# Constant products on TensorE in the waits of a mixture-of-experts stage, and a last block in smaller pieces

## What was changed

PE gets products of a constant with itself or with other constants, whose results nobody reads: two of 512 columns ahead of the wait for the mask, one ahead of the first gather, one behind it, and in every batch eight of 128 columns between the two halves of the down products. DVE signals the mask one operation earlier. The last token block's second half is split into two pieces of 256 columns (products, sigmoid, multiply, add, square). Its first half is multiplied by the gain ahead of the norm, and ACT applies the norm's scale to it while DVE scales the second half. One load signals another semaphore than before.

```diff
+        LAST_PIECES = ((0, 512), (512, 768), (768, 1024))
...
-                    sp.wait_ge(S("out_ready"), 2 * t + hf + 1)
+                    if t and hf == 0:
+                        sp.wait_ge(S("final_scaled"), 1)
+                    else:
+                        sp.wait_ge(S("out_ready"), 2 * t + hf + (1 - t))
...
             m.then_inc(S("x1_moved"), 1)
+            def keep_busy(bank, count):
+                for _ in range(count):
+                    mm(ps[:, bank, 0:P], C("ones"), C("ones"), start=True, stop=True)
+            def keep_busier(bank, count):
+                for _ in range(count):
+                    mm(ps[:, bank], C("ones"), c_all[:, 0:512], start=True, stop=True)
+            keep_busier(7, 2)
             pe.wait_ge(S("mask_ready"), 1)
...
             pe.wait_ge(S("h2_ready"), NT)
+            keep_busier(5, 1)
             pe.wait_ge(S("sel_ready"), 1)
             gather(0, 0)
+            keep_busier(5, 1)
...
                         for f in range(F // P):
+                            if f:
+                                keep_busy(6, 8)
                             pe.wait_ge(S(f"dn_landed{q}{f}"), 32 * (trip + 1))
...
-                order = [(j, hf) for j in range(WPG_PIECES) for hf in range(2)]
                 if t:
-                    order.sort(key=lambda x: x[1])
+                    order = [(j, 2 * piece[0] // D, *piece) for piece in LAST_PIECES for j in range(WPG_PIECES)]
...
-                open_half(0)
-                if t == NT - 1:
-                    square_half(0)
-                open_half(1)
+                for i in range(len(pieces)):
+                    open_piece(i)
+                    if t and i < 2:
+                        square_piece(i)
                 do(A(stat_a[:, 24:25], eps[:, 0:1], ACT.Sqrt))
...
+            a.wait_ge(S("rstd_ready"), 5)
+            copy(x1[:, 1, 0:512], gate[:, 0, 0:512], scale=stat[:, 11:12]).then_inc(S("final_scaled"), 1)
...
+            do(tt(ex, rmask, comb, ALU.add), "mask_ready")
             do(tt(stat[:, 20:22], m2, m1, ALU.subtract), "route_second")
-            do(tt(ex, rmask, comb, ALU.add), "mask_ready")
...
+                    if t and i == 0:
+                        do(tt(gate[:, 0, 0:512], x1[:, 1, 0:512], gfin[:, 0:512], ALU.mult))
...
-                for hf in range(2):
+                for hf in range(t, 2):
                     cols = slice(hf * 512, (hf + 1) * 512)
                     stt(x1[:, t, cols], x1[:, t, cols], stat[:, 10 + t:11 + t], gfin[:, cols], ALU.mult, ALU.mult)\
                         .then_inc(S("out_ready"), 1)
```

More of the change, by code:

```diff
@@ L347, in S, with ssq_of, gate_bank @@
             return sems[name]
+        def ssq_of(t, i):
+            at = 26 if i == 2 else 20 + 2 * t + i
+            return stat_a[:, at:at + 1]
+        def gate_bank(t, lo):
+            return 0 if t and lo == 768 else 2 * t + lo // 512
+        LAST_PIECES = ((0, 512), (512, 768), (768, 1024))
         GATE_MMS = 2 * KD * len(PRODUCTS)
@@ L429, in _ @@
             sp.wait_ge(S("ya_out"), NT)
-            sp.dma_start(neg_sb, neg).then_inc(S("ld_neg"), 16)
+            sp.dma_start(neg_sb, neg).then_inc(S("ld_crw"), 16)
             load_down(0, 0, 1, True, (2,))
@@ L1028, in _ @@
                 pe.wait_ge(S("h3T_low"), 2 * t + 2)
-                order = [(j, hf) for j in range(WPG_PIECES) for hf in range(2)]
                 if t:
-                    order.sort(key=lambda x: x[1])
-                for j, hf in order:
+                    order = [(j, 2 * piece[0] // D, *piece) for piece in LAST_PIECES for j in range(WPG_PIECES)]
+                else:
+                    order = [(j, hf, hf * 512, (hf + 1) * 512) for j in range(WPG_PIECES) for hf in range(2)]
+                for j, hf, lo, hi in order:
+                    if (t, j, lo) == (1, 0, 768):
+                        pe.wait_ge(S("gate_ready"), 1)
                     name, value = wpg_low(j)
@@ L1038, in _ @@
                         for wp, hp in PRODUCTS:
-                            m = mm(ps[:, 2 * t + hf], h3T_parts[hp][:, k, t * P:(t + 1) * P], w[wp][:, kk, hf * 512:(hf + 1) * 512],
+                            m = mm(ps[:, gate_bank(t, lo), lo - hf * 512:hi - hf * 512], h3T_parts[hp][:, k, t * P:(t + 1) * P],
+                                   w[wp][:, kk, lo:hi],
                                    start=k + wp + hp == 0, stop=k == KD - 1 and hp == 1)
@@ L1335, in _, with open_piece, square_piece @@
             for t in range(NT):
-                def open_half(hf):
-                    a.wait_ge(S("gate_out"), 2 * t + hf + 1)
+                pieces = LAST_PIECES if t else ((0, 512), (512, 1024))
+                def open_piece(i):
+                    lo, hi = pieces[i]
+                    at = 2 * t * 512 + lo
+                    a.wait_ge(S("gate_out"), 2 * t + i + 1)
                     a.wait_ge(S("rstd_ready"), 3 + t)
-                    A(gate[:, t, hf * 512:(hf + 1) * 512], ps[:, 2 * t + hf], ACT.Sigmoid, scale=stat[:, 8 + t:9 + t]).then_inc(
+                    A(gate[:, t, lo:hi], ps[:, gate_bank(t, lo), at % 512:at % 512 + hi - lo], ACT.Sigmoid, scale=stat[:, 8 + t:9 + t]).then_inc(
                         S("gate_ready"), 1)
[L1342 to L1345, removed]
+                def square_piece(i):
+                    cols = slice(*pieces[i])
+                    a.wait_ge(S("x3_ready"), 2 * t + i + 1)
+                    A(junk[:, cols], x1[:, t, cols], ACT.Square, accum_out=ssq_of(t, i))\
                         .then_inc(S("half_ssq"), 1)
-                open_half(0)
-                if t == NT - 1:
-                    square_half(0)
-                open_half(1)
+                for i in range(len(pieces)):
+                    open_piece(i)
+                    if t and i < 2:
+                        square_piece(i)
                 do(A(stat_a[:, 24:25], eps[:, 0:1], ACT.Sqrt))
-                if t < NT - 1:
-                    square_half(0)
-                square_half(1)
+                if t:
+                    square_piece(2)
+                else:
+                    square_piece(0)
+                    square_piece(1)
                 a.wait_ge(S("ssq_ready"), t + 1)
@@ L1581, in _ @@
                 low_part(n)
-            v.wait_ge(S("ld_neg"), 16)
+            v.wait_ge(S("ld_crw"), 32)
             def score(n):
@@ L1774, in _ @@
             for t in range(NT):
-                for hf in range(2):
[L1776 to L1782, removed]
+                pieces = LAST_PIECES if t else ((0, 512), (512, 1024))
+                for i, (lo, hi) in enumerate(pieces):
+                    at = 2 * t * 512 + lo
+                    v.wait_ge(S("gate_ready"), 2 * t + i + 1)
+                    do(tt(gate[:, t, lo:hi], gate[:, t, lo:hi], ps[:, 4 + at // 512, at % 512:at % 512 + hi - lo], ALU.mult))
+                    do(tt(x1[:, t, lo:hi], x1[:, t, lo:hi], gate[:, t, lo:hi], ALU.add), "x3_ready")
+                    if t and i == 0:
+                        do(tt(gate[:, 0, 0:512], x1[:, 1, 0:512], gfin[:, 0:512], ALU.mult))
+                    if t and i == 1:
+                        v.wait_ge(S("half_ssq"), 4)
+                        do(tt(ssq_of(1, 1), ssq_of(1, 0), ssq_of(1, 1), ALU.add))
+                v.wait_ge(S("half_ssq"), 5 if t else 2)
+                do(tt(stat_a[:, 28 + t:29 + t], ssq_of(t, t), ssq_of(t, 2 if t else 1), ALU.add), "ssq_ready")
                 v.wait_ge(S("rms_ready"), 6 + t)
-                do(N.reciprocal(stat[:, 10 + t:11 + t], stat_a[:, 10 + t:11 + t]))
-                for hf in range(2):
+                do(N.reciprocal(stat[:, 10 + t:11 + t], stat_a[:, 10 + t:11 + t]), "rstd_ready" if t else None)
+                for hf in range(t, 2):
                     cols = slice(hf * 512, (hf + 1) * 512)
```

## The computation

```python
def hierarchical_moe(h, w_router_group, w_router_expert, w_exp_gate, w_exp_up, w_exp_down):
    grp_w, grp_idx = lax.top_k(softmax(ht @ w_router_group), 1)
    sel = take_along_axis(exp_logits, grp_idx[:, :, None], axis=1)[:, 0]
    top_v, top_i = lax.top_k(sel, TOP_K_EXPERT)
    ...                                     # combine: weight of each token for each expert
    for g in range(N_EXPERT_GROUPS):
        hg = einsum('td,edf->tef', ht, w_exp_gate[g])
        hu = einsum('td,edf->tef', ht, w_exp_up[g])
        y = y + einsum('tef,efd->td', silu(hg) * hu * combine[:, g, :, None], w_exp_down[g])
x = x + hierarchical_moe(rmsnorm(x, norm_moe), ...)
ple_gate = sigmoid(rmsnorm(x, norm_ple) @ w_ple_gate)
x = x + ple_gate * (p @ w_ple_proj)
return rmsnorm(x, norm_final)
```

## Baseline

| | |
|---|---|
| time, median of 3 (lowest to highest) | 657.44 us (657.27 to 657.83) |
| the profiled execution: its time, its span | 656.19 us, 654.4 us |
| PE busy, weight load busy | 596.6 us (91%), 451.8 us (69%) |
| DVE, ACT, POOL busy | 268.6, 225.5, 103.3 us |
| mean granted clock of PE | 0.984 of full speed |

### One profiled run, no edit

How to read it: one execution, slowest core, us unless ns; L and a number is a source line. 1 busy time by engine, 2 the same in 40 slices (tenths; PEclk the granted TensorE clock), 3 DMA queues, 4 the chain that set the end, 5 groups by cost and what they waited for, 6 DMA issues and landing times.

```text
span 654.4 us, 9853 instructions
## 1 busy us (share of the span) xinstructions
PE 596.6 (91%) x4082; PEld 451.8 (69%) x4082; DVE 268.6 (41%) x434; ACT 225.5 (34%) x342; POOL 103.3 (16%) x81
## 2 busy tenths in 40 slices
PE   6999999999999999999999999799999997776895
PEld 5887789789889999988888987444434432322474
DVE  4259862643524544367652464511111111010273
ACT  2522324223202434445556643521212202101484
POOL 1000061150305100014547810000000000000000
PEclk9999999999999999999999999899999999897998
DMA  8533110010033857836251989989999999999901
GB/s 312 226 119 139 66 64 2 7 58 1 2 129 102 304 182 285 290 160 234 89 194 65 383 346 373 383 350 423 421 420 424 422 420 422 424 420 421 415 11 64
DMA packets 23076, 156.57 MB, mean 239 GB/s; under 512 B 2688, under 2 KB 2816, under 8 KB 4608
## 3 DMA queue, kind: packets, MB, share of 16 engines
q1 hardware_dynamic: 23040, 156.06, 60.6%
HBM read 155.00 MB, written 1.05 MB: 238 GB/s over the span
## 4 chain that ended last, share of the span: by engine, by line
PE 60%; SPq 16%; DVE 9%; DMA 6%; POOL 4%; issue 3%; ACT 2%; DVEq 0%; ACTq 0%
SPq L412 10%; PE ps L523 7%; SPq L420 5%; PE ps L785 5%; PE ps L819 5%; PE ps L776 4%; DMA mem_high<-wd 4%; PE ps L505 4%; PE ps L590 4%; PE ps L1039 3%; PE ps L905 3%; PE ps L965 3%; PE ps L672 3%; PE ps L656 3%; PE ps L942 2%
## 5 line engine op out<-in xcount | busy, mean ns | idle before, releaser
L1052 ACT ACTIVATE mem_low<-ps 128x512 f32<-128x512 f32 (+1 forms) x94 | 52.4, 587 | 147.6 <-PE ps L656 36.8
L1386 POOL TENSOR_TENSOR part<-mem_low,part 128x512 fp32r<-128x512 f32 x40 | 56.0, 1400 | 135.3 <-ACT part L1052 133.0
L965 PE MATMUL ps<-mem_low,mem_high 128*32 128x512 f32 x512 | 66.2, 645 | 10.2 <-DMA mem_low<-wgu 9.5
L819 PE MATMUL ps<-part 128*128 128x256 f32 x384 | 50.6, 287 | 0.8 <-ACT mem_high L1052 0.8
L819 PEld LDWEIGHTS ps<-part 128*128 128x128 f32 x384 | 47.3, 191 | 1.1 <-issue 1.0
L942 PEld LDWEIGHTS ps<-mem_high 128*128 128x128 f32 x264 | 32.4, 196 | 22.3 <-issue 22.3
L965 PEld LDWEIGHTS ps<-mem_low,mem_high 128*32 128x32 f32 x512 | 14.5, 113 | 46.6 <-issue 34.0
L1052 ACT ACTIVATE part<-mem_low 128x2048 fp32r<-128x2048 f32 x22 | 41.9, 1905 | 13.4 <-DMA mem_low<-stream 8.9
L1052 ACT ACTIVATE mem_high<-ps 128x512 f32<-128x512 f32 (+2 forms) x41 | 21.0, 512 | 73.7 <-PE ps L994 32.3
L1379 POOL TENSOR_TENSOR mem_low<-mem_low,mem_high 128x512 f32<-128x512 f32 x20 | 27.3, 1382 | 118.3 <-ACT mem_low L1052 109.1
L590 PE MATMUL ps<-mem_high,mem_low 128*128 128x256 f32 x192 | 45.6, 384 | 0.0
(11 more groups left out here) (260 smaller groups left out, 928.3 us busy)
## 6 DMA issues: line engine op xcount, KB each, us to landing
mem_low<-wgu SPq DMA_DIRECT2D x64, 1024.0 KB, 23.0
mem_low<-stream SPq DMA_DIRECT2D x41, 1024.0 KB, 5.0
mem_high<-wd SPq DMA_DIRECT2D x16, 1024.0 KB, 25.0
mem_low<-wd SPq DMA_DIRECT2D x16, 1024.0 KB, 21.3
mem_low<-wpg SPq DMA_DIRECT2D x4, 1024.0 KB, 25.9
mem_high<-crw SPq DMA_DIRECT2D x1, 1280.0 KB, 15.0
mem_low<-xT SPq DMA_DIRECT2D x4, 256.0 KB, 3.7
mem_low<-xtok SPq DMA_DIRECT2D x1, 1024.0 KB, 5.2
```

Source lines behind the costliest of these rows:

```text
L819: m = mm(ps[:, 6, c * T:(c + 1) * T], w_parts[part_slot(n)][wp][:, k, c * P:(c + 1) * P], hT_parts[hp][:, k], start=k + p == 0, stop=k == ...
L965: m = mm(ps[e * SLOTS:(e + 1) * SLOTS, 6], hg[:, k, e * SLOTS:(e + 1) * SLOTS], gu_w[q][j][e // 2][:, e % 2, k % 2], start=k == 0, stop=k ...
L1052: return A(o, i, ACT.Copy, scale=scale)
L1386: ins = Pg.tensor_tensor(low[:, cs], whole[:, cs], high[:, cs].bitcast(F32), ALU.subtract)
```

## Timing with the edit

The kernel needs nearly the same time, 0.26% less.

The kernel became a little faster: 655.67 us against 657.24 us, medians of 14 runs each, ratio 0.9974 with a 95% interval of 0.9963 to 0.9985. That is 1.7 us by the ratio (0.0026 x 657). Single runs of one kernel spread over 2.4 us (before) and 3.9 us (after), so one profiled execution cannot show a change of this size by its span: the profiled ones took 656.19 us before and 656.06 us after. They have to be compared stretch by stretch.

What follows compares the result with a forecast made beforehand. The prediction took the kernel as DMA-bound from the load restart at 426.6 us to the last expert batch, then a serial tail. Gains 1.8 - 0.3 + 0.9 = 2.4 us gave 655.0 us, range 653.8 to 657.2.

Steps and rivals of the forecast that it cites:

- The term of 0.7 us: In the tail, one of the two scalings leaves the path: 0.7 us saved.
- this step: At the routing, four products of 512 columns keep the clock high; first gate-and-up products end 1.7 to 1.9 us sooner.
- a later restart comes back at the end: From load restart to last expert batch, DMA-bound: every load after the first products moves with them, 1.7 to 1.9 us sooner.
- the step that failed: The tail from the last load to the end: scaling off the path and smaller last piece, 0.9 us gained in all.
- the two other terms: In the tail: last piece of 256 columns saves about 0.5 us; smaller products and two stores at once give 0.3 us back.
- a loss of 0.3 us: In the last batch's down wait of 1.39 us, eight products of 128 columns give back 0.3 us, up to 0.8 us.

## Review

### Why the prediction was right in its sum and wrong in the tail

The forecast was 655.0 us, 2.4 us less than before; measured were 655.67 us, and 1.7 us less by the ratio (0.9974). The sum was 1.8 us for the constant products in the waits of the routing, less 0.3 us for those between the two halves of the down products, plus 0.9 us for the tail, from the last load to the end (0.7 us for a scaling off the path, 0.5 us for a smaller last piece, less 0.3 us). The term of 0.7 us was not there; without it the sum is 1.7 us. That this meets the measured gain so closely is luck in part: timed one by one, the parts for the routing, the tail and the down products gained 3.0, 0.3 and -0.4 us, each with an interval 1.5 to 2 us wide, and these do not add up to 1.7 us.

**The main cause of the gain is the restart of the weight loads.** The loads of the third expert batch wait until the first gate-and-up products have read their buffers, and from there they run up to the last batch, each pair of 1 MB loads landing 4.97 us behind the one before, but for a few slips. Before, PE had stood idle for 2.35 us ahead of these products and had done little in the microseconds around that, its granted clock had fallen to the lower of its two levels, 1.2 GHz (0.50 of full speed from 422 to 428 us), and sixteen records took 3.64 us; with constant products in the waits the clock stayed at 2.4 GHz and they took 1.92 us. The loads restarted 12.2 us behind the start of the routing instead of 13.9 us. These products alone, with a mask signalled one operation earlier, gave a ratio of 0.9955 (0.9940 to 0.9971). The prediction had this step right, with 1.7 to 1.9 us against 1.7 us in the trace. The timed gain of that kernel, 3.0 us, is larger, though its interval begins at 1.9 us. A part of the difference shows in the traces: with the routing unchanged, the restart came 13.9 us behind the start of the routing in two profiled executions and 14.9 us in a third, where the clock fell sooner; with the constant products of the change it came 12.2 us behind in all four. The rest stays open.

The Trainium skill (TensorE: Matmul & The Clock Gate, "What's actually happening") says that a clock gate sets PE's rate by how busy PE has lately been. The trace agrees: granted clock 0.83 from 420 to 440 us before, 1.00 after.

**That a later restart comes back at the end was right, one to one it was not in every execution.** With four more constant products behind the first gather the clock stayed high, the restart came 3.1 us later than with the routing's constant products alone, the last load 3.2 us later, and the kernel took 658.84 us, more than the 657.36 us of before. That run also rules out that the high clock in itself made the gain. But from the restart to the last landing it took 182.7 us before, 184.0 us in the whole change and 184.2 us with the routing's constant products alone, and between 182.4 and 184.3 us in the eight profiled executions: slips in the landings took up to 1.5 us of a lead. That the gain reaches the end is shown by the timed medians, not by single traces.

**The tail was the step that failed.** The prediction took 0.7 us for the second of two scalings off the path, and 0.9 us for the tail in all. Counted from the end of the wait for the last load, the trace of the whole change shows 0.2 us, and so does that of a kernel with the smaller last pieces and the shared scaling alone; timed, that kernel measured a ratio of 0.9995 (0.9982 to 1.0009). The two last stores run as one block of 1.5 us. The second half was ready 0.7 us behind the first, at 651.96 us, but the first store's data moved from 652.15 to 652.85 us, and the second store's followed without a gap. So the first half set the end, and the second scaling was hidden behind the first store. The chain up to the first scaled half did what the two other terms said: from the start of the last sigmoid it took 4.13 us instead of 4.66 us (651.14 - 647.01, 651.29 - 646.63), 0.5 us less, most of it by the smaller sigmoid and square, with the table load of 1.28 us still between them; and the products of 256 columns ended 0.3 us later against the batch before them (the last sigmoid began 37.5 us behind the last load's wait, 647.01 - 609.48, and 37.2 us before, 646.63 - 609.40).

The Trainium skill (DMA: Bandwidth & Descriptors, "Issuing engines are not separate DMA queues") says that transfers started by ScalarE, SyncE or GpSimd run on the same 16 DMA engines and interleave there. Both stores here are issued by SyncE, so no run shows it for different issuers. That the two share the DMA engines does show: the second took 2.02 us from its issue to its landing where it was issued 0.66 us behind the first (before), and 2.31 us where it was issued 0.38 us behind (after).

**The down products cost about what was allowed for.** The prediction took a loss of 0.3 us, between nothing and 0.8 us, for the eight constant products of 128 columns in each down wait (its own numbers, 2.3 us of products in a wait of 1.39 us, make that 0.9 us; the products took 2.05 us). In the three profiled executions with them they cost nothing once; twice PE went on 0.8 us behind the landing, and 0.4 and 0.5 us of that reached the end. It was not the loads that differed: the last one landed 9.93 to 9.96 us behind the last gate-and-up load in all three. Where the last gate-and-up products ran at the low clock (3.25 and 3.52 us), the down products began late and the constant ones (2.05 us) outlasted the wait; where they ran at the high one (1.92 us), these fitted. Without the constant products the change measured 0.9964, with them 0.9980 beside it and 0.9974 the first time; the intervals overlap, so their average cost, between nothing and about 1 us, stays open. They did raise the clock (0.97 from 560 to 610 us, 0.90 before), which gained nothing in the batches before the last, where PE waits for loads.

So the gain of 1.7 us is that of the restart and 0.2 us of the tail, less what the down products took back, with shares that the timings do not fix; the 0.7 us that the prediction put on the second scaling was not there.

### What to carry to other kernels

Where a stretch is bound by loads, look for the instruction that releases the first of them: a microsecond there can be a microsecond at the end, and filling the waits ahead of it with work that nobody needs can be worth it for the clock of that instruction. Where PE waits for loads anyway, the same filler raised the clock and gained nothing. Put no such filler into a wait on the path whose length changes between executions, above all the last one. Before the last operation of a kernel is made faster, check when the data of its store and of the store ahead of it move: here an operation of 0.7 us was already hidden behind an earlier store whose data took 0.7 us.

### What the runs showed of the hardware

In these runs, loads issued far ahead did not make up for a delay. In the kernel of the whole change without the down products, the landings of each pair of 1 MB loads (semaphore events of the trace, us) come every 4.97 us, with one slip:

```
last of the pair   488.12  493.10  498.07  503.04  509.55  514.53  519.50
median of the 32   485.99  490.97  495.94  500.91  506.22  511.19  516.16
```

One step takes 6.51 us. The median event of the pair is late by 0.34 us only (5.31 us instead of 4.97), the last by 1.54 us, and it stays that late up to the end of the experts (3.34 us behind the median at 608.97 us, 2.13 us before the slip). PE waits for the last event of a pair, so a slip of a few parts delays all that waits for the landings behind it. Such slips, of 0.2 to 1.5 us, stand in six of the eight profiled executions, at other places in each. In the first profiled execution of the changed kernel the first pair behind the restart landed 1.0 us sooner than before (434.10 against 435.14 us), steps longer by 0.3, 0.6 and 0.4 us followed, and the last load ended its wait no sooner (609.48 against 609.40 us). That slips make a good part of the spread of the times is likely, but was not measured.

At the slip above a packet of the instruction queue moved 16,384 bytes for 1.10 us, from 502.92 us on. The Trainium skill (Runtime: NRT & Kernel Launch, "Instruction fetch mechanics") says that instructions are refilled in blocks of 16 KiB by DMA; the packet has that size. That it caused the slip is not shown, but the two come together: in the eight executions, behind the second pair of the restarted loads, each of the eight slips falls with such a packet, and eight more such packets passed without a slip, one of them at 447.50 us in the execution with the restart held back.
